# A decoder layer on eight cores: gathers of cached rows issued in the down layer, and two landing places that are used once

**Profiler page.** How to read it: one execution, slowest core, us unless ns; L and a number is a source line. 1 busy time by engine, 2 the same in 40 slices (tenths; PEclk the granted TensorE clock), 3 DMA queues, 4 the chain that set the end, 5 groups by cost and what they waited for, 6 DMA issues and landing times.

```text
span 725.5 us, 12123 instructions; the slowest of 8 cores (716.3 to 725.5 us)
## 1 busy us (share of the span) xinstructions
PE 672.0 (93%) x4731; PEld 553.7 (76%) x4731; DVE 542.1 (75%) x874; ACT 360.0 (50%) x594; POOL 97.5 (13%) x105
## 2 busy tenths in 40 slices
PE   3859999999999999999999998989789998799996
PEld 0339988888899999999999997867466664466664
DVE  1447987777788998589687868936757667799985
ACT  2056555544556666412111129524537845677772
POOL 4143000000000000022112306642220000000000
PEclk9969999999999999999999999999899999899998
DMA  8973488777333223768586437669439879999970
GB/s 226 350 221 110 117 253 261 231 252 261 137 118 106 95 92 103 213 193 256 171 264 172 142 97 223 202 176 288 137 87 172 205 222 306 327 331 318 337 276 16
DMA packets 39072, 146.26 MB, mean 202 GB/s; under 512 B 5343, under 2 KB 5983, under 8 KB 35416
## 3 DMA queue, kind: packets, MB, share of 16 engines
q1 hardware_dynamic: 36592, 140.07, 62.7%
q0 software_dynamic: 1904, 4.89, 2.9%
q10 hardware_dynamic: 520, 0.53, 0.3%
HBM read 144.93 MB, written 1.07 MB: 201 GB/s over the span
## 4 chain that ended last, share of the span: by engine, by line
PE 79%; DVE 6%; DMA 5%; issue 4%; POOL 3%; ACT 2%; SPq 0%; DVEq 0%; ACTq 0%; POOLq 0%
PE PS L2050 28%; PE PS L2001 17%; PE PS L2266 7%; PE PS L2267 7%; PE PS L2268 7%; DMA ada<-in_w_ada 4%; PE PS L1950 3%; PE PS L2145 2%; PE PS L2017 2%; DVE acc_s L1328 2%; POOL kc L870 1%; DMA raw_l<-in_w_late 1%; POOL vcache L870 1%; PE PS L2397 1%; PE PS L2379 1%
## 5 line engine op out<-in xcount | busy, mean ns | idle before, releaser
L2050 PE MATMUL PS<-X,wh 128*128 128x258 f32 x1120 | 203.5, 284 | 0.0
L2050 PEld LDWEIGHTS PS<-X,wh 128*128 128x128 f32 x1120 | 172.5, 189 | 12.8 <-issue 8.6
L2050 PE MATMUL PS<-X,wl 128*128 128x258 f32 x560 | 157.5, 281 | 0.0
L2050 PEld LDWEIGHTS PS<-X,wl 128*128 128x128 f32 x560 | 105.7, 189 | 0.0
L956 ACT ACTIVATE wh<-raw 128x640 fp32r<-128x640 f32 (+2 forms) x34 | 27.7, 814 | 110.6 <-PE PS L2001 91.5
L2001 PE MATMUL PS<-hl,wh 128*128 128x258 f32 x352 | 71.2, 284 | 0.0
L1021 ACT ACTIVATE wh<-S 128x512 fp32r<-128x512 f32 x80 | 50.3, 629 | 31.4 <-DVE S L1448 19.3
L1430 DVE TENSOR_TENSOR wl<-S,wh 128x512 fp32r<-128x512 f32 x80 | 55.0, 688 | 12.4 <-ACT wh L1021 11.6
L834 POOL TENSOR_TENSOR sq<-h 128x516 f32<-128x516 f32 x11 | 14.6, 1324 | 338.1 <-DVE h L1424 328.7
L2001 PEld LDWEIGHTS PS<-hl,wh 128*128 128x128 f32 x352 | 54.5, 189 | 0.0
L1345 DVE TENSOR_TENSOR wl<-raw,wh 128x768 fp32r<-128x768 f32 (+2 forms) x35 | 32.8, 939 | 27.5 <-ACT wh L956 27.4
(11 more groups left out here) (549 smaller groups left out, 1483.9 us busy)
## 6 DMA issues: line engine op xcount, KB each, us to landing
ada<-in_w_ada SPq DMA_DIRECT2D x24, 1024.0 KB, 7.8
raw<-in_w_gu SPq DMA_DIRECT2D x44, 512.0 KB, 4.8
raw_l<-in_w_late SPq DMA_DIRECT2D x35, 512.0 KB, 8.4
raw<-in_w_late SPq DMA_DIRECT2D x32, 512.0 KB
ada_l<-in_w_ada SPq DMA_DIRECT2D x24, 512.0 KB, 3.9
raw_e<-in_w_late SPq DMA_DIRECT2D x18, 512.0 KB
raw_b<-in_w_late SPq DMA_DIRECT2D x14, 512.0 KB, 9.8
raw<-in_w_dn SPq DMA_DIRECT2D x16, 384.0 KB, 5.1
```

Source lines behind the costliest of these rows:

```text
L2050: ins = mm(triple(i, PASS_BANK[j]), w[:, k, :], X[:, s, which, k, :], start=(j in (A11, A12, S1) and k == 0 and w is wh_ and which == 0), ...
```

**Old kernel.**

| what | value |
|---|---|
| median of three runs | 728.78 us (726.33 to 729.27) |
| the profiled execution: time, span of its slowest core | 727.6 us, 725.5 us (core 7) |
| spans of the eight cores | 716.3 to 725.5 us |
| TensorE busy | 672.0 us, 93% |
| VectorE busy | 542.1 us, 75% |
| ScalarE busy | 360.0 us, 50% |
| POOL busy | 97.5 us, 13% |
| DMA | 146.26 MB, 202 GB/s on the mean |

**Task.**

```python
mod = (silu(c) @ w_ada + b_ada).reshape(B, 3, 3, D_MODEL)     # shift, scale and gate of three sub-layers
h = x + 0.5 * mod[:, 0, 2] * swiglu(modulate(x, gn[0], mod[:, 0, 0], mod[:, 0, 1]), w_ffn1_gu, w_ffn1_down)
u = modulate(h, gn[1], mod[:, 1, 0], mod[:, 1, 1])
q, kv_c, kv_s, kv_w, g_nsa, h_cv, b_cv, c_cv, g_merge = split_projection(u, w_in)
# compressed keys: an MLP over blocks of 32 rows, one each 16 rows;  selected: the best 16 blocks of 64 rows
# o_nsa = sum over compressed, selected and window of gate * softmax(q k + rel_bias) v
y_cv = b_cv * conv3(c_cv * h_cv)
merged = sig(gA) * (o_nsa @ w_nsa_out) + sig(gB) * (y_cv @ w_conv_out)
h = h + mod[:, 1, 2] * (merged @ w_out)
h = h + 0.5 * mod[:, 2, 2] * swiglu(modulate(h, gn[2], mod[:, 2, 0], mod[:, 2, 1]), w_ffn2_gu, w_ffn2_down)
y = rms_norm(h, g_final)
```

**Change tried.** The sixteen gathers into `kc` and `vcache` are issued by POOL right behind the gathers of compressed rows, after a wait until the last unit of the gate and up layer is used. For that, both tiles lie at addresses that the down layer does not use, and smaller tiles (`vn`, `kcp`, `vcp`, `kcT`, `vc`, `stok`) move. The ring `ada_l` has 3 places instead of 4. Two landing places of late weights are added, 19 and 20 (`raw_g`), at the addresses where the merge gates `sgA` and `sgB` are written later. They open at unit 10, are used once each, by units 10 and 11, and do not return to the queue of free places; ScalarE waits for these units to be used before it writes a merge gate there.

```diff
+ADA_SUMS = 3
-OPENS = {24: range(10, 11), 58: range(11, 13), 62: range(13, 17), 68: range(17, 19)}
+ONCE = range(19, 21)
+OPENS = {10: ONCE, 24: range(10, 11), 58: range(11, 13), 62: range(13, 17), 68: range(17, 19)}
@@ _places
-        free.append((place, v))
+        if place not in ONCE:
+            free.append((place, v))
+ONCE_USED = max(v for v in range(V_END) if PLACE[v] in ONCE) + 1
@@ addresses
-        ada_l = at("ada_l", SET, [P, 4, 4 * 256])
+        ada_l = at("ada_l", SET + 4096, [P, ADA_SUMS, 4 * 256])
+        kc = at("kc", 7 * SET + 2 * T * 4, [P, NPG, P])
+        raw_g = at("raw_g", 3 * SET - 8192 - 32, [P, 2, 1024])
@@ SP
             def ada_sum_load(x):
-                if x >= 4:
-                    e.wait_ge(ada_added, x - 3)
+                if x >= ADA_SUMS:
+                    e.wait_ge(ada_added, x - ADA_SUMS + 1)
@@ late_load
+                elif x == 19:
+                    e.wait_ge(ada_added, N_SUM)
@@ the loop over the down units
-                    for x in range(3):
+                    for x in range(2):
                         ada_sum_load(x)
-                for x in SUM_AT.get(u - 4, []):
-                    if x + 3 < N_SUM:
-                        ada_sum_load(x + 3)
+                for x in SUM_AT.get(u - 3, []):
+                    if x + 2 < N_SUM:
+                        ada_sum_load(x + 2)
@@ POOL, behind the gathers of ch
+            e.wait_ge(unit_used, U_DN1)
+            for j in range(NPG):
+                for dst, name in ((kc, "sel_k"), (vcache, "sel_v")):
+                    e.indirect_dma_start(out=dst[:, j, :], out_offset=None, in_=d[name],
+                                         in_offset=bass.IndirectOffsetOnAxis(ap=row_ids[:, j:j + 1], axis=0)
+                                         ).then_inc(sel_in, 16)
             e.wait_ge(ssum_ready, 1)
             sum_squares(1)
...
-            for x in range(NPG):
-                cached_rows(x)
@@ ScalarE, the merge gates
+                    e.wait_ge(l_used, ONCE_USED)
```

More of the change, by code:

```diff
@@ L457, in build @@
         xtok = place(o_end, "xtok", [NO, 2, 512])
+        stok = place(o_end, "stok", [NO, 2, 256])
         sqn = place(o_end, "sqn", [P, KD, NO])
@@ L464, in build @@
         o_set = [0]
-        kc = place(o_set, "kc", [P, NPG, P])
-        vcache = place(o_set, "vcache", [P, NPG, P])
+        vn = place(o_set, "vn", [P, 2, 5, P])
+        kcp = place(o_set, "kcp", [P, NCP])
+        vcp = place(o_set, "vcp", [NCP, P])
+        kcT = place(o_set, "kcT", [P, NC])
+        vc = place(o_set, "vc", [NC, P])
         assert o_set[0] <= SET
         o_set[0] = SET
+        vcache = place(o_set, "vcache", [P, NPG, P])
         kw = place(o_set, "kw", [P, 4, P])
@@ L472, in build @@
         sgA = place(o_set, "sgA", [NR, 1024])
-        stok = place(o_set, "stok", [NO, 2, 256])
         assert o_set[0] <= 3 * SET
@@ L518, in build @@
         acc_of = [at("acc_n", o_norm[0], [P, NMOD, 4 * 256]), at("acc_s", o_S, [P, NMOD, 4 * 256])]
+        raw_g = at("raw_g", 3 * SET - 8192 - 32, [P, 2, 1024])
+        raw_g_lo = at("raw_g_lo", 3 * SET - 8192 - 32, [P, 2, 1024], F32R)
         raw_v = at("raw_v", 7 * SET, [P, 2, 1024])
@@ L550, in sum_place @@
         def sum_place(x):
-            return x % 4
+            return x % ADA_SUMS
         def sum_in(x):
@@ L628, in landing @@
             for first, n, places in ((0, 4, (raw_l, raw_l_lo)), (4, 2, (raw_e, raw_e_lo)), (11, 2, (raw_h, raw_h_lo)),
-                                     (13, 4, (raw_b, raw_b_lo)), (17, 2, (raw_v, raw_v_lo))):
+                                     (13, 4, (raw_b, raw_b_lo)), (17, 2, (raw_v, raw_v_lo)), (19, 2, (raw_g, raw_g_lo))):
                 if first <= x < first + n:
@@ L669, in build @@
         ada_in = [sem(f"ada_in{i}") for i in range(ADAS)]
-        ada_late_in = [sem(f"ada_late_in{i}") for i in range(4)]
+        ada_late_in = [sem(f"ada_late_in{i}") for i in range(ADA_SUMS)]
         ada_used, ada_turned, ada_copied = sem("ada_used"), sem("ada_turned"), sem("ada_copied")
@@ L691, in build @@
         land_in = [sem(f"land_in{i}") for i in range(8)] + ada_first_in + x_in + [cond_in]
+        land_in += [sem(f"land_once_in{i}") for i in range(len(ONCE))]
         l_hi, l_lo, l_used = sem("l_hi"), sem("l_lo"), sem("l_used")
@@ L970, in late_split @@
                 n = columns(v)
-                e.wait_ge(land_in[PLACE[v]], 16 * (LOADS[v] + 1 + (PLACE[v] >= 8)))
+                e.wait_ge(land_in[PLACE[v]], 16 * (LOADS[v] + 1 + (8 <= PLACE[v] < 19)))
                 if v >= LS:
```

**Estimate beforehand.** TensorE, busy 93%, bounds the kernel, with recoverable waits between 425 and 531 us. Core 7 gains 4.1 + 1.5 + 2.9 + 1.9 = 10.4 us, core 5 5.8, becoming slowest; the span falls 6.4, giving 722 us, range 715.5 to 729.5.

**After the run.** The kernel now needs 1.1% less time.

The changed kernel takes 721.02 us, the median of six executions, against 728.02 for the kernel before in its six. The ratio is 0.9893, with a 95% interval from 0.987 to 0.9916. The profiled execution took 719.46 us with a span of 717.3, core 7 being the slowest again; the row that answers to core 5 of the earlier trace rows is lower by 8.2 us, that of core 7 by 8.2 too.

What follows compares the result with a forecast made beforehand.

Steps and rivals of the forecast that it cites:

- the likeliest case: The forecast itself: whole kernel at 722 us, range 719 to 725, given a chance of 0.50.
- The gathers leave POOL's queue: After the down layer: `qblk` cleared at about 447, `prow` wait and half clock behind it gone; 4.1 us core 7, 0 core 5.
- The tables go out 7 us earlier, so the whole score wait goes: Attention: bias tables issued at about 475.3, TensorE's wait for scores gone; 1.5 us on core 7, 1.0 on core 5.
- a subtraction with slack behind it: VectorE at 488 to 493: the mask add's hold would fall on such a subtraction, leaving the sum unchanged.
- The K copy keeps 1.5 of 4.42 us, because units 22 and 23 are next: TensorE's wait for VectorE's K copy in attention: late weight units 22 and 23 leave 1.5 us, gain 2.9, bounds 0 to 4.4.
- The once-used places end VectorE's 1.08 us: Loads up to unit 21 wait for a unit two places earlier, ending VectorE's 1.08 us wait for ScalarE before the held subtraction.
- The clock: TensorE's half rate ends: behind `prow` 1.2 and about 0.4 us on core 7, behind the K copy 1.9 on both cores.
- Gathers beside the down layer cost 0: Down layer's first 31 us: 1 MB more traffic, POOL's sums of squares catch up, no VectorE hold; cost 0.
- Three places for the tile sums cost 0: Down layer, SP's loads: units 9, 13 and 29 released later but hidden; cost 0, bounds 0 to 4.0 us for unit 29.
- The rival of starved down weights: Down layer: units 9, 13 and 29 land in 9 us and more, costing 7.2 us, kernel at 729 to 735; chance 0.09.

Runs made afterwards that it cites:

- e1: The changed kernel with the sixteen gathers issued behind the copy `ho` again, ring of three and once-used places kept: 725.93 us, ratio 0.9962 to the kernel before.
- e2: The changed kernel without the two once-used landing places, so unit 10 waits for unit 0 again: 722.85 us, ratio 0.9922 to the kernel before.
- e8: The changed kernel run once more, unedited, beside other runs on one chip: 721.12 us, ratio 0.992 to the kernel before.

**Why the prediction was right or wrong.**

The time, 721.02 us, is 1 us from the forecast of 722 and within the likeliest case's range of 719 to 725. The sum behind it holds two missed steps and two mis-sized ones that nearly cancel, so that it came so near is in part luck.

- *The gathers leave POOL's queue*: right. The clear stands at 449.14, 20.4 us behind the norm's first row (428.71); 447 was 20.7 behind 426.28. VectorE's 6.15 us, the 2.51 for `prow` and the lower clock behind it are gone, and e1 brings the wait back.
- *The tables go out 7 us earlier, so the whole score wait goes*: the first half is right (478.20 less the down layer's later end, 2.4, is 475.8; 475.3 was forecast; the masks followed 12.8 us behind, not 16.9), the second failed. I set aside the hold by the mask add as one that would fall on "a subtraction with slack behind it". It fell on the one that the first scores are queued behind: 1.9 us on core 7 where 1.5 was to go, 2.2 on core 5 where 1.0 was. By the Trainium skill (SBUF — State Buffer, "Who interferes with whom") the two engines block each other for whole instructions. The 5.30 us beside an add of 4.63 agrees; the rule was named and its consequence was put in the wrong place.
- *The K copy keeps 1.5 of 4.42 us, because units 22 and 23 are next*: the size was near (0.52), the cause was not. Units 22 and 23 were issued when forecast (490.46 for the first; 488 and the 2.4 make 490.4), but the copy waited for neither. By e2 and e1 this wait hangs on whether the hold lies ahead of the first scores or behind them, and the earlier tables alone move it ahead on all eight cores. The two waits together were forecast at 1.5 us on core 7 and are 2.4.
- *The once-used places end VectorE's 1.08 us*: right in sign. Ahead of the held subtraction VectorE stands 0.45 us on core 7, and 1.49 in e2; what that is worth in time is not told from the noise.
- *The clock*: mis-sized. For core 7 the terms made 3.5 us (1.6 and 1.9) and 4.0 was measured, with a new stretch behind the scores and the one behind `conv_a` gone. For core 5 the term was 1.9 and 7.3 was measured, so core 5 did not stay at 719.1 but came to 716.7.
- *Gathers beside the down layer cost 0*: failed. Its two reasons, POOL's squares and VectorE's subtractions, hold, but TensorE's signals, and with them ScalarE's splits, were late: 3.3 us on core 7 and 1.4 on core 5, and 6.9 on core 7 in e8. That took back a third of core 7's gain, and core 7, not core 5, was the last, at 717.3.
- *Three places for the tile sums cost 0*: nearly. Units 9 and 13 were the tight ones, as forecast, late by up to 1 us; unit 29 by 0.2 of the bounded 4.0. The rival of starved down weights did not decide, since that stayed under TensorE's cover on most cores.

**What to carry to other kernels.**

When a long instruction of one engine holds another's, moving it earlier moves the hold, not its cost: ask which instruction it will fall on and what is queued behind that. A place where the issuing engine is idle is not free for that alone: look at what the others wait for there, and issue gathers two at a time between other work rather than sixteen in a row (the down layer was shorter for it here; the kernel's time was not shown to be). And a loader that waits for a ring should have what others need ahead of that wait in its queue, not behind it.

**What the hardware showed that I had not expected.**

The same wait of 2.3 us for `conv_a` was followed by the lower clock level in the kernel before and by the full one in the changed kernel, on the same core; a wait of 1.89 us was followed by the lower one, where one of 1.51 was not. So the length of one wait did not tell what came behind it here, and what did stays open; the clock was worth 4.0 us on core 7 and 7.3 on core 5, against 6.0 and 1.2 us of waits. A burst of sixteen gathers in the first 30 us of the down layer lengthened it by up to 6.9 us on cores 5 to 7, though TensorE, VectorE and ScalarE have no part in them; on core 7 it was TensorE's signal that came late, by about 4 us, and not a load.
